# A hybrid decoder layer on eight cores: x copied to the output in memory, normalised rows accumulated there, and row blocks spread

### What is the reference?

```python
for i in range(DEPTH):                       # DEPTH = 1; x is (32, 2048, 1024) float32
    h = rmsnorm(x, g_pre[i])
    proj = h @ w_in[i]                       # 1024 -> 2048
    val, gate = proj[..., :MIX_W], proj[..., MIX_W:]
    u_pool, u_ssm, q = ...                   # 384, 384, 256 columns of val
    y_pool = pool_mixer(u_pool, ...)         # causal window means minus identity, linear map
    y_ssm = s5_mixer(u_ssm, ..., w_glu[i])   # state space scan, gelu, then z = y @ w_glu; GLU
    y_att = memory_attention(q, mem, ...)    # 4 heads into 256 memory tokens per sequence
    y = jnp.concatenate([y_pool, y_ssm, y_att], axis=-1) * jax.nn.silu(gate)
    out = y @ w_out[i]
    x = x + rmsnorm(out, g_post[i])
```

### What was edited?

For the tiles 0 to N-2, ScalarE issues four DMAs of 1 MB each during the GLU of the tile, which copy the tile's x in memory to `out`; the GpSimd DMA then goes from the normalised block in `ons` to `out` with an add there, and the SyncE store of these tiles is gone, so out_norm(j + 4) waits for that one DMA. The last tile keeps its path. kT_copy moves ahead of the third pooled copy on ScalarE. The blocks of the next tile are prepared at other places of the round, and the eighth block (position 7) of a tile is now squared, scaled and turned during the GLU of its own round, the two memory blocks behind it at wider gaps.

```diff
--- before.py
+++ after.py
@@ -325,8 +325,9 @@
         o_n = sig("out_normed", [(n, k) for n in tn for k in range(8)])
         x_last = [sig(f"x_last{j}_ld", range(1), 16) for j in range(8)]
         o_x = sig("out_added", range(8))
-        x_add = [sig(f"x_added{k}", [(n, j) for n in range(N - 1) for j in (k, k + 4)], 16) for k in range(4)]
-        out_st = [sig(f"out{k}_st", [(n, j) for n in tn for j in (k, k + 4)], 16) for k in range(4)]
+        x_out = sig("x_to_out", [(n, q) for n in range(N - 1) for q in range(4)], 16)
+        out_st = [sig(f"out{k}_st", [(n, j) for n in range(N - 1) for j in (k, k + 4)], 16) for k in range(4)]
+        last_st = [sig(f"last{k}_st", [(N - 1, j) for j in (k, k + 4)], 16) for k in range(4)]
 
         def rows(d, n, j):
             b, i = tiles[n]
@@ -368,11 +369,8 @@
 
             def store(n, j):
                 k = j % 4
-                if n + 1 < N:
-                    e.wait_ge(x_add[k].sem, x_add[k].at(n, j))
-                else:
-                    e.wait_ge(o_x.sem, o_x.at(j))
-                e.dma_start(out=rows(out_d, n, j), in_=ons[n % 2][k].v()).then_inc(out_st[k].sem, 16)
+                e.wait_ge(o_x.sem, o_x.at(j))
+                e.dma_start(out=rows(out_d, n, j), in_=ons[n % 2][k].v()).then_inc(last_st[k].sem, 16)
 
             def turn_x(front):
                 q = fpos[front]
@@ -447,28 +445,12 @@
                 advance(of_tile(n)[7])
                 for f in of_tile(n)[8:]:
                     advance(f)
-                for f in F[:1]:
+                for f in F[:2]:
                     advance(f)
-                store(n - 1, 0)
-                for f in F[1:2]:
-                    advance(f)
-                store(n - 1, 1)
                 for f in F[2:3]:
                     load_next(f)
-                for j in range(2, 6):
-                    store(n - 1, j)
-                for f in F[2:3]:
                     turn_x(f)
-                for f in F[3:4]:
-                    load_next(f)
-                    turn_x(f)
-                store(n - 1, 6)
-                for f in F[4:5]:
-                    advance(f)
-                store(n - 1, 7)
-                for f in F[5:6]:
-                    advance(f)
-                for f in F[6:7]:
+                for f in F[3:7]:
                     advance(f)
             e.wait_ge(gmm.sem, gmm.at(N - 1, 7))
             for j in range(8):
@@ -476,7 +458,8 @@
             for j in range(8):
                 store(N - 1, j)
             for j in range(4, 8):
-                e.wait_ge(out_st[j % 4].sem, out_st[j % 4].at(N - 1, j))
+                e.wait_ge(out_st[j % 4].sem, out_st[j % 4].at(N - 2, j))
+                e.wait_ge(last_st[j % 4].sem, last_st[j % 4].at(N - 1, j))
 
         def scalar_program(e):
             def gate_cast(p):
@@ -508,6 +491,12 @@
                 e.activation(out=hTs[0].v([[1, 1024]], off=j * 1024), in_=tr[j % 2].v(),
                              func=AF.Copy).then_inc(hT_cp.sem, 1)
 
+            def x_to_out(n, q):
+                b, i = tiles[n]
+                part = [d[b, i * T + 256 * q:i * T + 256 * q + 256, :].rearrange("(p r) d -> p (r d)", r=2)
+                        for d in (out_d, x_d)]
+                e.dma_start(out=part[0], in_=part[1]).then_inc(x_out.sem, 16)
+
             def glu_tanh(n, u):
                 e.wait_ge(glu_mm.sem, glu_mm.at(n, u))
                 if u > 1:
@@ -620,7 +609,7 @@
 
             def gate_phase(n):
                 F = of_tile(n + 1) if n + 1 < N else []
-                here = ((0, 1), (2, 2), (3, 3), (5, 4), (6, 5)) if n == 0 else ((2, 6), (5, 7))
+                here = ((0, 1), (2, 2), (3, 3), (5, 4), (6, 5)) if n == 0 else ((3, 5), (5, 6))
                 if n == 0:
                     square(F[0])
                 y_gelu(n, 0)
@@ -631,7 +620,7 @@
                     if k == 1:
                         decay_rows(n, 2)
                         if n > 0 and F:
-                            square(F[5])
+                            square(F[4])
                         lag_copy(n, 1)
                     if k == 2:
                         yg_copy(n, 0)
@@ -768,11 +757,13 @@
 
             for n in range(1, N):
                 F = of_tile(n + 1) if n + 1 < N else []
-                now = of_tile(n)[6 if n == 1 else 8:]
+                now = of_tile(n)[6 if n == 1 else 7:]
                 for j in range(6):
                     glu_tanh(n - 1, j)
-                    if j < len(now):
-                        square(now[j])
+                    if j < 4:
+                        x_to_out(n - 1, j)
+                    if j % 2 == 0 and j // 2 < len(now):
+                        square(now[j // 2])
                 decay_rows(n, 0)
                 q_copy(n, 0)
                 ug_copy(n, 0)
@@ -782,13 +773,13 @@
                 for k in range(3):
                     for f in F[k:k + 1]:
                         square(f)
+                    if k == 2 and tiles[n][1] == 0:
+                        kT_copy(tiles[n][0])
                     pool_copy(n, k)
-                if tiles[n][1] == 0:
-                    kT_copy(tiles[n][0])
                 for u in U:
                     score_exp(n, u, 0)
-                    if F and u in (2, 3):
-                        square(F[u + 1])
+                    if F and u == 3:
+                        square(F[3])
                     out_square(n - 1, 2 * u)
                     out_rstd(n - 1, 2 * u)
                     score_exp(n, u, 1)
@@ -955,7 +946,8 @@
                 o = 4 * (j % 2)
                 k = j % 4
                 if j >= 4:
-                    e.wait_ge(out_st[k].sem, out_st[k].at(n, j - 4))
+                    st = out_st[k] if n + 1 < N else last_st[k]
+                    e.wait_ge(st.sem, st.at(n, j - 4))
                 elif j < 3:
                     e.wait_ge(gmm.sem, gmm.at(n, 7))
                 elif n > 0:
@@ -1195,7 +1187,7 @@
 
             def gate_phase(n):
                 F = of_tile(n + 1) if n + 1 < N else []
-                spots = iter(F[4:8] if n else F[:6])
+                spots = iter(F[3:7] if n else F[:6])
 
                 def next_scale():
                     for f in itertools.islice(spots, 1):
@@ -1231,12 +1223,12 @@
 
             for n in range(1, N):
                 F = of_tile(n + 1) if n + 1 < N else []
-                now = of_tile(n)[6 if n == 1 else 8:]
+                now = of_tile(n)[6 if n == 1 else 7:]
                 for p, j in enumerate(order(n)):
                     if p < 6:
                         glu_mult(n - 1, p)
                     u_copy(n, j)
-                    if p % 2 == 0 and p // 2 < len(now):
+                    if p % 2 == 1 and p // 2 < len(now):
                         h_scale(now[p // 2])
                 window_sum(n - 1, 2)
                 pool_gate(n - 1, 2)
@@ -1248,15 +1240,13 @@
                 out_norm(n - 1, 0)
                 out_norm(n - 1, 1)
                 att_scale(n, 0)
-                for f in F[1:2]:
-                    h_scale(f)
                 carry_in(n, 1)
                 rotate_in(n, 1, 0)
                 out_norm(n - 1, 2)
                 rotate_in(n, 1, 1)
                 out_norm(n - 1, 3)
                 att_scale(n, 1)
-                for f in F[2:3]:
+                for f in F[1:2]:
                     h_scale(f)
                 scans(n, 1)
                 out_norm(n - 1, 4)
@@ -1265,7 +1255,7 @@
                 att_scale(n, 2)
                 rotate_out(n, 1, 1)
                 out_norm(n - 1, 6)
-                for f in F[3:4]:
+                for f in F[2:3]:
                     h_scale(f)
                 att_scale(n, 3)
                 out_norm(n - 1, 7)
@@ -1296,7 +1286,9 @@
             def residual(n, j):
                 k = j % 4
                 e.wait_ge(o_n.sem, o_n.at(n, j))
-                e.dma_start(out=ons[n % 2][k].v(), in_=rows(x_d, n, j), accum_op=ALU.add).then_inc(x_add[k].sem, 16)
+                if j == 0:
+                    e.wait_ge(x_out.sem, x_out.at(n, 3))
+                e.dma_start(out=rows(out_d, n, j), in_=ons[n % 2][k].v(), accum_op=ALU.add).then_inc(out_st[k].sem, 16)
 
             def halo_move(n):
                 e.wait_ge(pdiff.sem, pdiff.at(n, 2))
@@ -1345,19 +1337,19 @@
                 front_rstd(f)
             for n in range(1, N):
                 F = of_tile(n + 1) if n + 1 < N else []
-                now = of_tile(n)[6 if n == 1 else 8:]
+                now = of_tile(n)[6 if n == 1 else 7:]
                 for j in range(6):
                     ssm_gate(n - 1, j)
-                    if j < len(now):
-                        front_rstd(now[j])
+                    if j % 2 == 0 and j // 2 < len(now):
+                        front_rstd(now[j // 2])
                 halo_move(n - 1)
                 for f in F[:3]:
                     front_rstd(f)
                 for j in range(8):
                     residual(n - 1, j)
```

(6 more changed lines are left out.)

### What did one profiled run look like?

How to read it: one execution, slowest core, us unless ns; L and a number is a source line. 1 busy time by engine, 2 the same in 40 slices (tenths; PEclk the granted TensorE clock), 3 DMA queues, 4 the chain that set the end, 5 groups by cost and what they waited for, 6 DMA issues and landing times.

```text
span 990.9 us, 17027 instructions; the slowest of 8 cores (982.0 to 990.9 us)
## 1 busy us (share of the span) xinstructions
PE 915.3 (92%) x5688; PEld 454.9 (46%) x5688; DVE 669.4 (68%) x791; ACT 643.6 (65%) x932; POOL 194.5 (20%) x227
## 2 busy tenths in 40 slices
PE   1888869999999999999999999999899999999976
PEld 1565334544554445544454444544454445544433
DVE  4874548766965777667865767666765777656737
ACT  6666587368845796478745776478645796368624
POOL 1400601312131211222131201221131211111020
PEclk9988889999999999999999999999999999999989
DMA  8915707449824796069713996069823793049144
GB/s 257 241 49 171 109 1 163 94 89 252 192 65 96 174 242 148 2 146 242 171 46 89 219 186 160 1 146 224 163 64 97 173 248 80 1 102 211 38 162 170
DMA packets 102421, 135.75 MB, mean 137 GB/s; under 512 B 69632, under 2 KB 74432, under 8 KB 102336
## 3 DMA queue, kind: packets, MB, share of 16 engines
q1 hardware_dynamic: 91392, 101.50, 38.2%
q0 software_dynamic: 10800, 33.10, 20.3%
q10 hardware_dynamic: 144, 0.07, 0.0%
HBM read 88.57 MB, written 33.55 MB: 123 GB/s over the span
## 4 chain that ended last, share of the span: by engine, by line
PE 69%; DMA 14%; ACT 6%; issue 4%; DVE 4%; SPq 1%; POOL 1%; ACTq 0%; DVEq 0%; POOLq 0%
PE ps_all L1416 30%; PE ps_all L1598 17%; PE ps_all L1394 6%; PE ps_all L1409 5%; DMA xn<-x 3%; DMA wkv<-w_kv 2%; PE ps_all L1541 2%; DMA late<-x 2%; DMA slot_a<-x 2%; DMA csT<-x 2%; PE ps_all L1519 2%; DMA out<-late 1%; DMA out<-slot_a 1%; PE ps_all L1474 1%; ACT ld L603 1%
## 5 line engine op out<-in xcount | busy, mean ns | idle before, releaser
L1598 PE MATMUL ps_all<-late,Gt 128*128 128x512 bf16 x1024 | 233.6, 382 | 7.0 <-DVE Gt L988 6.8
L1416 PE MATMUL ps_all<-slot_a,wi 128*128 128x512 bf16 x832 | 191.0, 385 | 4.6 <-ACT Gt L615 2.6
L1416 PE MATMUL ps_all<-late,wi 128*128 128x512 bf16 x832 | 186.8, 382 | 4.3 <-ACT Gt L615 2.9
L1598 PEld LDWEIGHTS ps_all<-late,Gt 128*128 128x128 bf16 x1024 | 96.0, 98 | 132.9 <-issue 26.4
L1416 PEld LDWEIGHTS ps_all<-slot_a,wi 128*128 128x128 bf16 x832 | 79.8, 99 | 100.3 <-issue 12.2
L1416 PEld LDWEIGHTS ps_all<-late,wi 128*128 128x128 bf16 x832 | 79.9, 98 | 99.0 <-issue 7.5
L1286 POOL TENSOR_TENSOR st_in<-st_in,small 128x1 f32<-128x1 f32 x72 | 65.4, 909 | 287.7 <-ACT junk L503 287.7
L558 ACT ACTIVATE junk<-ps_all 128x1024 bf16<-128x1024 f32 x64 | 65.5, 1024 | 52.1 <-PE ps_all L1598 49.7
L964 DVE SCALAR_TENSOR_TENSOR late<-ps_all,st_out,gpost 128x1024 f32<-128x1024 f32 x40 | 51.3, 1282 | 53.7 <-ACT st_out L567 43.4
L503 ACT ACTIVATE junk<-xn 128x1025 bf16<-128x1025 f32 x67 | 70.8, 1057 | 21.3 <-DMA xn<-x 20.9
L1293 POOL TENSOR_TENSOR Gt<-late,Gt 128x512 bf16<-128x512 f32 x48 | 55.3, 1155 | 133.4 <-DVE late L873 133.4
(11 more groups left out here) (152 smaller groups left out, 1334.7 us busy)
## 6 DMA issues: line engine op xcount, KB each, us to landing
xn<-x SPq DMA_DIRECT2D x59, 512.0 KB, 5.3
out<-late SPq DMA_DIRECT2D x40, 512.0 KB, 5.9
late<-x POOLq DMA_DIRECT2D x32, 512.0 KB, 8.5
slot_a<-x POOLq DMA_DIRECT2D x24, 512.0 KB, 7.6
out<-slot_a SPq DMA_DIRECT2D x24, 512.0 KB, 5.8
Gt<-w_in SPq DMA_DIRECT2D x9, 512.0 KB, 17.1
xn<-mem SPq DMA_DIRECT2D x8, 512.0 KB, 4.1
wi<-x SPq DMA_DIRECT2D x8, 512.0 KB, 8.8
```

Of the source, the lines that this page charges most:

```text
L1416: ins = e.matmul(bank.v([[1, 512]], off=512 * h), lhsT=wi.v([[1, 128]], off=dc * 2048 + col), rhs=hTs[n % 2].v([[1024, 4], [1, 128]], off= ...
L1598: ins = e.matmul(out_bank(n, j).v([[1, 512]], off=512 * h), lhsT=Gt.v([[1, 128]], off=c * 1024 + j * 128), rhs=wo.v([[1, 512]], off=c * 10 ...
```

### How fast was the old version?

| | before |
|---|---|
| time, median of 2 runs | 996.55 us (996.17 to 996.93) |
| the profiled execution's own time | 992.47 us |
| its span, slowest core (3) | 990.9 us; the cores lie between 982.0 and 990.9 us |
| busy: PE, DVE, ACT, POOL | 92%, 68%, 65%, 20% |
| granted TensorE clock, by core | 0.975 to 0.982 |
| the chain that ended last: PE, DMA, ACT, issue, DVE | 69%, 14%, 6%, 4%, 4% |
| HBM read, written | 88.57 MB, 33.55 MB |
| DMA from issue to landing, median: xn<-x, late<-x, slot_a<-x, out<-late, out<-slot_a | 5.3, 8.5, 7.6, 5.9, 5.8 us |

### Faster or slower?

New time over old: 1.1342, so slower.

The change made the kernel slower: 1145.98 us (median of 11 runs, 1122.83 to 1173.87) against 995.15 us (10 runs, 988.90 to 1003.66), ratio 1.1342 with a 95% interval of 1.1255 to 1.1429. The profiled execution took 1122.83 us, its slowest core 1121.2 us, 130.3 us more than before. Executions in which the cores of one die ran longer at a lower granted clock are in the medians given here, but not in the ratios.

What follows compares the result with a forecast made beforehand. The prediction took TensorE to bound the kernel where the change acts; 996.5 us minus 9 us of gains plus 2 us for ScalarE's issues made 989.5, so it predicted 990 us, range 981 to 1006.

Steps and rivals of the forecast that it cites:

- The bound by TensorE: Main loop: TensorE idles 3.1 us per round on average, so about 18 us in six rounds are all reordering can return.
- The gains: TensorE waits saved in the main loop: 4 us on kT, 4 on the silu, 1 on the norms, 9 in all.
- TensorE's wait on the copy of kT: Scores wait 5.6 us in three rounds; moving the kT copy ahead of the third pooled copy saves 4 us.
- the silu behind a late load: Stores leave SyncE's queue of row loads, whose waiting square holds the silu; 4 of TensorE's lost 5.5 us return.
- the norms: One of two DMAs leaves the ring from ons through add and store to the next norm; TensorE gains 1 us.
- An added DMA and a store give way to a copy and an add, so I take it as unchanged: DMA share of the main-loop rounds, 0.61 to 0.66, was taken to stay the same after the change.
- The slower end that the prediction named: Eighth block, turned in the GLU during the 4 MB copy, lands 2.6 us late in six rounds; about 1012 us.
- a slower end beyond 2%: Whole kernel slower by over 2%: chance 0.10, against 0.85 for within 2% and 0.05 for faster by over 2%.
- ScalarE's issue time, 2 us: ScalarE issuing four copies among the tanhs of the GLU costs about 2 us, set against the gains.

### Why was the prediction wrong?

The forecast was 990 us, a little faster; the kernel took 1145.98 us against 995.15.

**The main cause.** The four copies of 1 MB that ScalarE issues in each GLU run at the same time as what SyncE's queue has there: the DMA transposes that turn the last two row blocks of the round, and the loads behind them. The longest turn of a row block took 30.3 to 46.0 us, by core, instead of 9.2 to 16.2, and three loads of memory blocks took 30 to 33 us in the slowest core (17 to 45 over all cores), where the median before was 4.1. In the slowest core TensorE waited 126 us for them in the GLU: 56 us for the transposed block itself, 20 us through VectorE, which waited for a buffer that a transpose still read, and 50 us through ScalarE, whose square waited for a load with the next tanh behind it. All else waits behind TensorE, which comes back at a lowered clock (0.50 granted in the standstill, 0.73 in the ten us from 470) and spent 20.8 us more on the same matmuls. With the copies taken out and x added in SBUF as before, all new places kept, the kernel took 979.13 us; with the same copies issued behind the last tanh of the GLU it took 1012.48 us (one run).

**The bound by TensorE, not contradicted.** In three rounds before the change TensorE idled 3.1 us on average, so I took 18 us as all that a reordering can give back. The kernel without the copies gained 2.0% (1.4 to 2.6%, which is 14 to 26 us); its slowest core ended 13.6 us earlier.

**The gains, right in kind and about a third too small.** I took 4 us for TensorE's wait on the copy of kT, 4 for the silu behind a late load, 1 for the norms, 9 in all. In the kernel without the copies the wait on kT (5.6 us) is gone, the silu's fell from 5.5 to 1.2, the norms' from 1.7 to 0.4, and 2.8 us more came from the GLU. All of it was there in the full change too, under a loss ten times as large.

**The step that failed.** "An added DMA and a store give way to a copy and an add, so I take it as unchanged" compares the DMA work of a whole round and puts its price at nothing. The bytes are indeed the same (135.7 MB in either profile), though memory is written nearly twice as much (62.91 MB instead of 33.55). But they now stand in another place. The old adds and stores were spread one by one over the output projection, eight of each, 512 KB at a time with the norms between them. The copies are 4 MB handed over in about 8 us, in a stage where transposes and loads stand on the critical path. An average share of 0.61 to 0.66 says nothing on that. The price of the copies in that stage, with the add in memory, was about 16% of the time: a ratio of 1.134 with them and of 0.980 without. The add alone can't be what costs so much, since it was all there in the kernel that took 1012.48 us.

**The slower end that the prediction named was the right collision in the wrong size.** It was the turn of the eighth block, delayed by the copies: the block scaled 4 us into the GLU and its turn landing 14.63 us later, 2.6 us late in each of six rounds, 1012 us in all. That is still within 2% of the time before, so the chance of 0.10 for a slower end beyond 2% had no mechanism behind it that reached so far. In the round followed above the eighth block was scaled 6.8 us into the GLU and not 4. The 14.63 us was the landing of one 512 KB load in a round with no such copies: a bound for a queue under the old load, taken as the bound under the new one. The copies' own length, 4.19 MB at the 257 GB/s of the first slice of the page before, is 16 us, a first estimate of what a transpose might wait in all; it would still have been too small. In the stall that I followed it was not the eighth block but already the seventh, whose transpose was issued 0.1 us after the first copy and landed 40.48 us later, with the eighth's behind it. And the loads were left out, though the gain of 4 us on the silu rested on the very same chain: a square that waits for a load and holds what stands behind it in ScalarE's order. The old places didn't save the kernel either: with the copies in the GLU and every block where it had been, it took 1092.76 us (one run).

**ScalarE's issue time, 2 us, a small matter.** Each issue took 0.52 us (0.63 at most), and in the round followed no tanh was late by it.

**What the pieces say.** The same copies in pieces of 64, 8 and 1 KB gave longest turns of up to 46.0, 32.1 and 21.4 us, and the kernel's ratios were 1.134, 1.120 and 1.050. Stores of the same 4 MB from SBUF, in 8 KB pieces, gave 20.8 us and 1.055. The Trainium skill, "DMA: Bandwidth & Descriptors", section "Queues, rings and completion order", says that a DMA engine goes round between the queues that have work for it and changes only when a whole packet is through. The order of the three copies agrees with it, as far as shorter pieces make for shorter turns. But a packet on that page is a run of several descriptors, typically 9 to 17, and no row here shows how many pieces made one turn. Nor is it the whole, since 1 KB pieces still cost 5%, part of which is ScalarE's issue time (up to 9.30 us for one copy in 1 KB pieces).

**What stays open.** Why a transpose or a load suffers so much from a copy is not settled. In the stall the transposes and loads held half of the DMA engines' time for 1.12 MB, and in its 20 us of standstill 53 GB/s were moved at 92% busy, so it isn't bandwidth alone; whether the DMA engines wait for each other within a transpose was not tried. The late loads were each issued right behind a transpose in the same queue, though in the stall single 4 KB packets of such loads took up to 8.75 us themselves. A copy of 4 MB beside plain loads with no transpose in flight was not tried, so it isn't shown that loads would be late without the transposes, nor that transposes suffer more. Part of the difference between copies and stores may be that the stores are over sooner (12.6 against 19.7 us).

### What carries over to other kernels?

Before a bulk transfer is moved to "a stage where DMA is idle", list what small transfers of that stage stand on the critical path, loads as well as transposes, and which engine's program order stands behind each: with 4 MB handed over at once in that stage this kernel was 13% slower than before; with the same 4 MB issued behind it it was within 2% of before (one run), though still 3% slower than without the copies. A change that joins two ideas should be timed in halves: the new places alone were worth about 2%, and the copy hid that. Where a wait grows with the load on a queue, price it with the length of what will be queued, not with the longest landing seen before.

### What did the runs show of the hardware?

- A DMA transpose of 256 KB, landed in 4.1 us at the median before the change (16.2 at most), took up to 46.0 us beside 4 MB from memory to memory on another queue; one held the issuing sequencer for 31.23 us. A plain load of 512 KB, issued right behind a transpose in the same queue, took up to 44.7 us (median before 4.1).
- Pieces of 1 KB moved the same 4 MB as fast as pieces of 64 KB (landing 19.1 against 19.3 us at the median on the slowest cores) and did the neighbour less harm, but issuing one such copy held ScalarE's queue for up to 9.30 us instead of 0.63.
- Idle gaps, up to 27 us long here, cost more than themselves: the u products took 371 and 362 ns on average instead of 326 and 332, and all matmuls together 20.8 us more. The Trainium skill, "TensorE: Matmul & The Clock Gate", part 1, has the array's clock halved by default and released by work; the granted clock of 0.50 from 450 to 470 us and 1.00 from 480 us on agrees.
